# Hybrid attention block on one core: turning the probabilities ahead of the next scores in two attention steps of each pair

## The chip, the core and the metric

The kernel runs on one core of one Trainium2 chip. The metric is the device time of one execution in microseconds (us). TensorE (PE) does matrix products, VectorE (DVE) and ScalarE (ACT) work element by element, GpSimd (POOL) issues some transfers, and SyncE (SP) issues most of them. Each engine works through its own queue in order; semaphores tie the queues together.

## The reference

One layer of a decoder block on 512 tokens of width 1024, all in float32. The part that matters here is the attention: 8 heads of width 64, and with 512 tokens in blocks of 256 every query sees all earlier keys, so each head is plain causal attention with a relative bias:

```python
proj = h @ w_in                       # q, k, v, u_pool, u_conv, gate logits
logits = einsum(q, k) * scale + bias  # masked above the diagonal
probs = softmax(logits)
out = einsum(probs, v)
gates = sigmoid(g_logits + b_gate)    # 3 * 1024 columns
```

A pooling branch and a convolution branch (31 taps) are computed from the same projection; the three branches are gated and summed, projected, and followed by a SwiGLU feed-forward layer.

## The kernel before

**Numbers as two parts.** A float32 operand is split into a high and a low part of the faster type fp32r. ACT makes the high part (`w_hi`), DVE subtracts it and makes the low part (`w_lo`), and TensorE does three products where one would do (`mm3`, L1745 to L1747). One *unit* is 128 output columns: 8 blocks of the contraction times 3 products of 128x512, so 24 matmuls.

**Pairs of heads.** Heads are handled in four pairs, p = 0 to 3. Pair p has 2 + (5, 6, 6, 7)[p] units: q, k, and then gate columns. TensorE's queue alternates: unit j of the pair (step j), and after it the attention work of step j (`attention_step(p, j)`), which I call the slot of step j. The units are independent of the attention, so they are what TensorE does while DVE and ACT work on the softmax.

**Attention as eight items.** Item i = 4 * head + query tile has a row block of 128 queries and w = 128, 256, 384 or 512 keys. It goes through:

- `scores(p, i)`, TensorE, L1827 and L1828: two matmuls into bank 3 + i % 2; for i >= 2 they wait for `s_read`, that is until DVE has read item i - 2.
- `logits(p, i)`, DVE, L1265 and L1266: bias, scale and the row's extreme.
- `exp(p, i)`, ACT, L768: writes `prob[:, i % 2]` and the row sum.
- `normalise(p, g)`, DVE, L1273 and L1277: one reciprocal for items 2g and 2g + 1, then two scalings of `prob`, each signalling `p_ready`.
- `turn_probs(p, i)`, TensorE, L1837: i % 4 + 1 transposes of 128x128; they wait for `p_ready` of their own item. `prob` is the operand that is loaded as weights, so the wait stands before a weight load.
- `pT_hi_part` (ACT, L777) and `pT_lo_part` (DVE, L1283) take the turned tile away, in the next step.

In step j, DVE's queue holds, in this order: `w_lo` of the unit after next (L1128), the attention work of that step, and then, for pairs 0 to 2, convolution taps (L1252), four instructions for each of the steps listed in

```python
TAPS = ({1: 0, 2: 2, 3: 4, 6: 6}, {0: 8, 1: 10, 2: 12, 6: 14, 7: 16},
        {0: 18, 1: 20, 2: 22, 3: 24, 6: 26, 7: 28}, {})
```

Step 2 has taps in pairs 0, 1 and 2. Pair 3 has none. DVE's step 3 is logits of items 0 and 1 and `normalise(p, 0)`; its step 4 is logits of items 2 and 3, `pT_lo` of items 0 and 1, and `normalise(p, 1)`. In pair 3 (`last`) some LayerNorm work of the convolution branch stands between these, with waits of TensorE on `ln_dve`.

Of the kernel before, what the change touches and what calls it, by code (L numbers as in the profile page):

```python
# [156 lines left out]
def build(nc, x, x_cols, pre_mix_g, w_in, w_branch, w_out, w_ffn_in, w_ffn_out, vecs, post_mix_g, pre_ffn_g, post_ffn_g,  # L157
# [107 lines left out]
    with ExitStack() as ctx:  # L265
# [1476 lines left out]
        def _(pe):  # L1742
            def mm3(dst, a_hi, a_lo, b_hi, b_lo, start, stop, resumed=False):

                pe.matmul(dst, a_hi, b_hi, start=start, stop=False, skip_group_check=resumed)  # L1745
                pe.matmul(dst, a_hi, b_lo, start=False, stop=False, skip_group_check=resumed)  # L1746
                return pe.matmul(dst, a_lo, b_hi, start=False, stop=stop, skip_group_check=resumed)  # L1747
# [71 lines left out]
            def scores(p, i):  # L1819
                head, qt = divmod(i, 4)  # L1820
                w = (qt + 1) * P
                q = slice(qt * P, qt * P + P)
                if i >= 2:

                    pe.wait_ge(s_read, 8 * p + i - 1)

                pe.matmul(bank[3 + i % 2][:, 0:w], q_parts[:, head, q], k_hi2[:, head, 0:w], start=True, stop=False)  # L1827
                pe.matmul(bank[3 + i % 2][:, 0:w], q_parts[:, head, q], k_lo2[:, head, 0:w], start=False, stop=True)\  # L1828
                  .then_inc(s_full, 1)

            def turn_probs(p, i):
                qt = i % 4
                pe.wait_ge(p_ready, 8 * p + i + 1)
                if i >= 2:
                    pe.wait_ge(t_read, 8 * p + i - 1)
                for kb in range(qt + 1):
                    ins = pe.transpose(bank[5 + i % 2][:, kb * P:(kb + 1) * P],  # L1837
                                       prob[:, i % 2, kb * P:(kb + 1) * P], ident[:, :])
                ins.then_inc(t_full, 1)

            def attend(p, head):

                pe.wait_ge(t_read, 8 * p + 4 * head + 4)
                pe.wait_ge(vo_read, 3 * p + 1 + head)
                for kb in range(TOK):
                    q = slice(kb * P, SEQ)
                    pe.matmul(bank[7][:, q], v_parts[:, head, kb, :], pT_hi[:, kb, q], start=kb == 0, stop=False)  # L1847
                    ins = pe.matmul(bank[7][:, q], v_parts[:, head, kb, :], pT_lo[:, kb, q], start=False,  # L1848
                                    stop=kb == TOK - 1)
                ins.then_inc(vo_full, 1)  # L1850

            def attention_step(p, j):
                last = p == PAIRS - 1
                if last and j == 0:

                    pe.wait_ge(ln_dve, 1)
                    pe.wait_ge(t_read, 8 * p)
                    for n, part in enumerate((t1, t2)):
                        for c in range(2):
                            ins = pe.matmul(bank[5][:, :], mean_w[:, :], part[:, c, :], start=(n + c == 0),  # L1860
                                            stop=(n + c == 2))
                    ins.then_inc(ln_mm, 1)
                if last and j == 2:
                    pe.wait_ge(ln_dve, 3)
                    for n, part in enumerate((t1, t2)):
                        for c in range(2):
                            ins = pe.matmul(bank[6][:, :], mean_w[:, :], part[:, c, :], start=(n + c == 0),  # L1867
                                            stop=(n + c == 2))
                    ins.then_inc(ln_mm, 1)
                if j == 2:  # L1870
                    pe.wait_ge(acc_dve, FIRST_UNITS + 2 * p + 2)
                    if p == 0:
                        pe.wait_ge(v_kept, TOK)
                    scores(p, 0)
                    scores(p, 1)
                if j == 3:
                    scores(p, 2)
                    scores(p, 3)
                    if last:
                        pe.wait_ge(ln_dve, 4)  # L1880
                    turn_probs(p, 0)
                    turn_probs(p, 1)
                if j == 4:
                    scores(p, 4)
                    scores(p, 5)
                    turn_probs(p, 2)
                    turn_probs(p, 3)
                    if last:

                        pe.wait_ge(vo_read, 3 * p + 1)  # L1890
                        for t in range(TOK):
                            ins = pe.transpose(bank[7][:, t * P:(t + 1) * P], t3[:, 0, t * P:(t + 1) * P], ident[:, :])
                        ins.then_inc(ln_mm, 1)
                if j == 5:
                    if last:
                        pe.wait_ge(ln_dve, 5)
                    attend(p, 0)
                    scores(p, 6)
                    scores(p, 7)
                    turn_probs(p, 4)  # L1900
                    turn_probs(p, 5)
                if j == 6:
                    turn_probs(p, 6)
                    turn_probs(p, 7)
                    if last:

                        pe.wait_ge(vo_read, 3 * p + 2)
                        pe.wait_ge(ln_dve, 6)
                        for t in range(TOK):
                            ins = pe.transpose(bank[7][:, t * P:(t + 1) * P], t3[:, 1, t * P:(t + 1) * P], ident[:, :])  # L1910
                        ins.then_inc(ln_mm, 1)
                if j == 7:
                    if last:
                        pe.wait_ge(ln_dve, 7)
                    attend(p, 1)
                    if last:

                        pe.wait_ge(br_split, 1)
                        pe.wait_ge(pool_w_split, 2)
                        for c in range(2):  # L1920
                            mm3(bank[5 + c][:, :], pool_w_hi[:, c, :], pool_w_lo[:, c, :], t1[:, c, :],
                                t2[:, c, :], True, True).then_inc(br_mm, 1)

            def pair_steps(p):
                for j in range(pair_size(p)):
                    u = pair_first(p) + j
                    pe.wait_ge(lo_done, u + 1)
                    pe.wait_ge(*pair_unit_freed(p, j - RING))
                    unit(u % RING, bank[unit_bank(u)], h_hi, h_lo).then_inc(unit_done, 1)
                    if p and pair_size(p - 1) + j < PAIR_STEPS:  # L1930
                        attention_step(p - 1, pair_size(p - 1) + j)
                    attention_step(p, j)
# [257 lines left out]
```

## Time and profile before

| what | value |
|---|---|
| time, median of 3 runs | 698.02 us (697.25 to 698.41) |
| profiled execution, its own time | 697.11 us |
| span of that execution (first to last instruction) | 695.0 us |
| TensorE busy, share of the span | 687.5 us, 99% |
| VectorE busy | 548.4 us, 79% |
| ScalarE busy | 364.8 us, 52% |
| GpSimd busy | 234.4 us, 34% |
| mean granted TensorE clock | 0.998 of 2.4 GHz |

The profiled execution lies 0.91 us below the median of the runs, and 2.1 us of it lie outside the span. The page gives busy shares over the whole span; what a change in one stage does is read from that stage. The stage with the four pairs lies between about 68 and 267 us of the span.

### The profile page before, as it was taken

The numbers are of one execution on the slowest core, as the hardware profiler recorded it, in microseconds if no ns is written. First come the engines' busy times: TensorE is split into PE (matmuls) and PEld (weight loads), VectorE is DVE, ScalarE is ACT, GpSimd is POOL, SyncE is SP. The second block draws the span as 40 slices with busy tenths as digits, with TensorE's granted clock in tenths as the row PEclk, the third lists the DMA queues.
The fourth block names the chain that finished last, engine by engine and source line by source line (L and its number), as shares of the span: only waits on it lengthen the run. The fifth ranks groups of instructions, "written<-read, shape, count | busy, mean of one in ns | idle before, by whom it ended". The sixth has DMA issues, their size and how long they took to land.

```text
span 695.0 us, 10966 instructions
## 1 busy us (share of the span) xinstructions
PE 687.5 (99%) x3983; PEld 608.8 (88%) x3983; DVE 548.4 (79%) x801; ACT 364.8 (52%) x590; POOL 234.4 (34%) x206
## 2 busy tenths in 40 slices
PE   9999999999999999999999999999999999999996
PEld 7888888888888888888889999999999999888885
DVE  6584889778876666886479988888888787888997
ACT  7552555545546555233456555455445545656673
POOL 0845221222222000670224465556557640000123
PEclk9999999999999999999999999999999999999999
DMA  8534999989997523226302313312332234565563
GB/s 348 188 110 135 259 232 229 257 205 257 217 225 208 139 90 121 92 91 228 136 31 92 117 66 121 121 70 111 121 121 75 106 121 154 197 196 192 175 206 139
DMA packets 38562, 109.43 MB, mean 157 GB/s; under 512 B 4016, under 2 KB 4152, under 8 KB 38336
## 3 DMA queue, kind: packets, MB, share of 16 engines
q1 hardware_dynamic: 30512, 85.90, 35.6%
q0 software_dynamic: 8000, 23.07, 15.6%
q8 instruction: 21, 0.34, 0.2%
q14 instruction: 13, 0.11, 0.1%
q10 hardware_dynamic: 16, 0.00, 0.0%
HBM read 106.85 MB, written 25.19 MB: 190 GB/s over the span
## 4 chain that ended last, share of the span: by engine, by line
PE 99%; POOL 0%; DVE 0%; POOLq 0%; DVEq 0%; ACT 0%; issue 0%; ACTq 0%
PE bank L1745 31%; PE bank L1747 31%; PE bank L1746 31%; PE bank L1837 1%; PE bank L1827 1%; PE bank L1828 1%; PE bank L1848 1%; PE bank L1847 1%; PE bank L1976 1%; PE bank L1772 0%; PE bank L1761 0%; PE bank L1775 0%; PE bank L1778 0%; PE bank L1765 0%; PE bank L1860 0%; PE bank L1867 0%
## 5 line engine op out<-in xcount | busy, mean ns | idle before, releaser
L1745 PE MATMUL bank<-h_hi,w_hi 128*128 128x512 f32 (+1 forms) x312 | 118.2, 379 | 0.0
L1747 PE MATMUL bank<-h_hi,w_lo 128*128 128x512 f32 (+1 forms) x312 | 116.5, 374 | 0.0
L1746 PE MATMUL bank<-h_lo,w_hi 128*128 128x512 f32 (+1 forms) x312 | 116.4, 373 | 0.0
L1128 DVE TENSOR_TENSOR w_lo<-raw,w_hi 128x1024 fp32r<-128x1024 f32 x53 | 70.4, 1330 | 31.8 <-ACT w_hi L675 31.3
L1747 PEld LDWEIGHTS bank<-h_hi,w_lo 128*128 128x128 f32 x312 | 58.8, 188 | 10.6
L1745 PE MATMUL bank<-tm_hi,blk_hi 128*128 128x256 f32 x240 | 68.0, 283 | 0.0
L1746 PE MATMUL bank<-tm_lo,blk_hi 128*128 128x256 f32 x240 | 68.0, 283 | 0.0
L1747 PE MATMUL bank<-tm_hi,blk_lo 128*128 128x256 f32 x240 | 68.0, 283 | 0.0
L1746 PEld LDWEIGHTS bank<-h_lo,w_hi 128*128 128x128 f32 x312 | 58.8, 189 | 9.7
L1745 PEld LDWEIGHTS bank<-h_hi,w_hi 128*128 128x128 f32 x312 | 58.8, 188 | 9.5
L1568 DVE TENSOR_TENSOR blk_lo<-raw_pair,blk_hi 128x512 fp32r<-128x512 f32 (+1 forms) x40 | 60.4, 1509 | 8.4 <-ACT blk_hi L987 8.4
L987 ACT ACTIVATE blk_hi<-raw_pair 128x512 fp32r<-128x512 f32 (+1 forms) x40 | 33.7, 843 | 54.3 <-DVE raw_pair L1574 54.3
L1745 PE MATMUL bank<-w_hi,s_hi 128*128 128x512 f32 x154 | 60.0, 390 | 0.0
L1746 PE MATMUL bank<-w_lo,s_hi 128*128 128x512 f32 x154 | 59.9, 389 | 0.0
L1747 PE MATMUL bank<-w_hi,s_lo 128*128 128x512 f32 x154 | 59.9, 389 | 0.0
L632 POOL TENSOR_TENSOR w_sum<-raw_pair 128x512 f32<-128x512 f32 x20 | 29.1, 1453 | 87.4 <-DMA raw_pair<-in_w_ffn_in_dram 87.4
L1012 ACT ACTIVATE w_hi<-raw 128x1024 fp32r<-128x1024 f32 (+1 forms) x39 | 40.9, 1049 | 33.1 <-PE bank L1747 33.1
L1634 DVE TENSOR_TENSOR w_lo<-raw,w_hi 128x1024 fp32r<-128x1024 f32 (+1 forms) x39 | 49.0, 1257 | 9.9 <-ACT w_hi L1012 9.8
L675 ACT ACTIVATE w_hi<-raw 128x1024 fp32r<-128x1024 f32 x43 | 45.4, 1055 | 16.8 <-PE bank L1747 15.0
L1745 PEld LDWEIGHTS bank<-tm_hi,blk_hi 128*128 128x128 f32 x240 | 45.4, 189 | 0.0
L1746 PEld LDWEIGHTS bank<-tm_lo,blk_hi 128*128 128x128 f32 x240 | 45.4, 189 | 0.0
L1747 PEld LDWEIGHTS bank<-tm_hi,blk_lo 128*128 128x128 f32 x240 | 45.4, 189 | 0.0
(279 smaller groups left out, 1884.7 us busy)
## 6 DMA issues: line engine op xcount, KB each, us to landing
raw<-in_w_in_dram SPq DMA_DIRECT2D x41, 512.0 KB, 5.2
raw_pair<-in_w_ffn_in_dram SPq DMA_DIRECT2D x40, 512.0 KB, 3.9
comb<-in_w_ffn_out_dram POOLq DMA_DIRECT2D x30, 512.0 KB, 7.6
raw<-comb SPq DMA_DIRECT2D x20, 512.0 KB, 3.6
raw<-in_w_ffn_out_dram SPq DMA_DIRECT2D x15, 512.0 KB, 3.8
comb<-comb POOLq DMA_DIRECT2D x10, 512.0 KB, 4.6
raw<-in_w_branch_dram SPq DMA_DIRECT2D x8, 512.0 KB, 3.2
raw<-in_w_out_dram SPq DMA_DIRECT2D x8, 512.0 KB, 3.3
```

Of the source, the lines that this page charges most:

```text
L632: pool.tensor_tensor(w_sum[:, 0, :], m21, m22, ALU.add).then_inc(w_summed, 1)
L675: act.activation(w_hi[:, ring_slot(u, slot), :], raw[:, slot, :], ACT.Copy).then_inc(hi_done, 1)
L987: act.activation(dst, src, ACT.Copy).then_inc(blk_hi_done, 1)
L1012: act.activation(w_hi[:, down_slot(n), used], raw[:, u % RING, used], ACT.Copy).then_inc(hi_done, 1)
L1128: dve.tensor_tensor(dst, src_hi[0], src_hi[1], ALU.subtract).then_inc(lo_done, 1)
L1568: dve.tensor_tensor(dst, src, part.bitcast(F32), ALU.subtract).then_inc(blk_lo_done, 1)
L1634: dve.tensor_tensor(w_lo[:, down_slot(n), used], raw[:, u % RING, used], w_hi[:, down_slot(n), used].bitcast(F32), ALU.subtract).then_inc( ...
L1745: pe.matmul(dst, a_hi, b_hi, start=start, stop=False, skip_group_check=resumed)
L1746: pe.matmul(dst, a_hi, b_lo, start=False, stop=False, skip_group_check=resumed)
L1747: return pe.matmul(dst, a_lo, b_hi, start=False, stop=stop, skip_group_check=resumed)
L1827: pe.matmul(bank[3 + i % 2][:, 0:w], q_parts[:, head, q], k_hi2[:, head, 0:w], start=True, stop=False)
L1828: pe.matmul(bank[3 + i % 2][:, 0:w], q_parts[:, head, q], k_lo2[:, head, 0:w], start=False, stop=True)\
```

## The change

In the slot of step 3 TensorE turned the probabilities of items 0 and 1 after the scores of items 2 and 3; now it turns them first. In the slot of step 4 the same is done with the probabilities of items 2 and 3 and the scores of items 4 and 5. No instruction is added or removed, no transfer is touched, and no other engine's queue changes.

```diff
                 if j == 3:
-                    scores(p, 2)
-                    scores(p, 3)
                     if last:
                         pe.wait_ge(ln_dve, 4)
                     turn_probs(p, 0)
                     turn_probs(p, 1)
+                    scores(p, 2)
+                    scores(p, 3)
                 if j == 4:
+                    turn_probs(p, 2)
+                    turn_probs(p, 3)
                     scores(p, 4)
                     scores(p, 5)
-                    turn_probs(p, 2)
-                    turn_probs(p, 3)
                     if last:
 
                         pe.wait_ge(vo_read, 3 * p + 1)
```

## Rows read from the trace of the kernel before

**Rows 1.** The page, busy time: us, share of the span, instructions.

```profile
PE 687.5 (99%) x3983; PEld 608.8 (88%) x3983; DVE 548.4 (79%) x801; ACT 364.8 (52%) x590; POOL 234.4 (34%) x206
```

**Rows 2.** The waits of TensorE's matmul row, whole span: us, times, longest.

```profile
PE bank L1761 <- POOL ident L521: 1.5, 1, 1.5
```

**Rows 3.** The chain that ended last, pair 0, slot of step 3: start, us, what.

```profile
83.03 0.17 PE bank L1827
...
83.84 0.33 PE bank L1837 x3
84.17 0.23 PE bank L1745
```

**Rows 4.** Timeline, weight loads (PEld), pair 0, around the slot of step 3.

```profile
82.64 0.19 PEld L1827 LDWEIGHTS bank<-k_hi,q_parts 128*128 128x128 f32 x1
...
83.45 0.48 PEld L1837 LDWEIGHTS bank<-ident,prob 128*128 128x128 f32 x3
```

**Rows 5.** Timeline, DVE, pair 0: taps of step 2, then the two scalings of step 3.

```profile
77.39 2.73 DVE L1252 SCALAR_TENSOR_TENSOR conv_acc<-u_conv,half_dw,conv_acc 128x512 f32<-128x512 f32 x4
...
82.86 0.29 DVE L1277 TENSOR_SCALAR prob<-prob,row_inv 128x128 f32<-128x128 f32 x1
...
83.06 0.35 DVE L1277 TENSOR_SCALAR prob<-prob,row_inv 128x256 f32<-128x256 f32 x1
```

**Rows 6.** Timeline, pairs 1, 2, 3: step 3's scalings, first score; pair 1's next logits.

```profile
128.21 0.19 PEld L1827 LDWEIGHTS bank<-k_hi,q_parts 128*128 128x128 f32 x1
...
128.43 0.55 DVE L1277 TENSOR_SCALAR prob<-prob,row_inv 128x128 f32<-128x128 f32 x2
...
131.45 0.55 DVE L1266 CUSTOM_DVE_ANT_0 neg_logit<-bank,bias_h 128x384 f32<-128x384 f32 x1
...
179.16 0.19 PEld L1827 LDWEIGHTS bank<-k_hi,q_parts 128*128 128x128 f32 x1
...
179.37 0.55 DVE L1277 TENSOR_SCALAR prob<-prob,row_inv 128x128 f32<-128x128 f32 x2
...
230.36 0.55 DVE L1277 TENSOR_SCALAR prob<-prob,row_inv 128x128 f32<-128x128 f32 x2
...
232.49 0.33 PE L1827 MATMUL bank<-k_hi,q_parts 128*128 128x384 f32 x1
```

**Rows 7.** Timeline, pair 0, slot of step 4.

```profile
89.27 0.19 PEld L1827 LDWEIGHTS bank<-k_hi,q_parts 128*128 128x128 f32 x1
...
89.38 0.84 DVE L1277 TENSOR_SCALAR prob<-prob,row_inv 128x384 f32<-128x384 f32 x2
...
89.76 0.47 DVE L1277 TENSOR_SCALAR prob<-prob,row_inv 128x512 f32<-128x512 f32 x1
...
90.28 0.20 PEld L1837 LDWEIGHTS bank<-ident,prob 128*128 128x128 f32 x2
```

**Rows 8.** The chain, the seven transposes of step 4, pairs 0, 1 and 2.

```profile
90.12 0.82 PE bank L1837 x7
...
135.67 0.76 PE bank L1837 x7
...
186.62 0.80 PE bank L1837 x7
```

**Rows 9.** Timeline, pair 3, slot of step 0: a wait of TensorE on DVE.

```profile
212.48 1.23 DVE L1388 TENSOR_TENSOR t<-conv_acc,t 128x1024 fp32r<-128x1024 f32 x1 [0.40 <-ACT t L865]
...
213.75 0.77 PEld L1860 LDWEIGHTS bank<-t,mean_w 128*128 128x128 f32 x4 [0.41 <-DVE t L1388]
```

**Rows 10.** The chain, pair 3: four matmuls of 128x512 in step 0 and in step 2.

```profile
213.77 1.18 PE bank L1860 x4
...
225.84 0.91 PE bank L1867 x4
```

**Rows 11.** The chain, pair 0, step 5: a score of 384 columns behind a 128-column matmul.

```profile
97.61 0.23 PE bank L1827
```

**Rows 12.** Five us behind that wait: stretch, length, PE busy (instructions), granted clock, DMA share, GB/s.

```profile
213.00:218.00 5.00, 5.00 (x23) 1.00 0.93 144
```

## The prediction

> **What bounds the kernel now.** I read the page first. TensorE is busy for 687.5 us of a span of 695.0 [rows 1]. A share of 99% alone could hide waits, because a matmul's record is longer than its distance to the next one, so the second view is the list of waits: for the matmul row it knows a single one, 1.5 us at the very start [rows 2]. The third is the chain of work that ended last. It runs through TensorE almost from beginning to end, and it counts a 128x512 matmul at 0.23 us, its distance to the next. That is the view that shows small waits: a group there is longer than the same group elsewhere. The reader is to see that TensorE sets the end, that every instruction in its queue lies on the path, and that DVE and ACT matter only by what makes TensorE wait. An idle moment of TensorE in the pairs is paid in full, since what comes later (gating, projection, feed-forward) is the same unbroken queue.
>
> The fourth view is the timeline of the slots. There I compare two moments for each pair: when TensorE reaches the slot, and when the probabilities are ready.
>
> **Part 1: the reordering itself.** The same instructions run, so only the borders between them change. The slot of step 3 in pair 0 runs on the chain from 83.03 to 84.17: four score matmuls in 0.81 us, three transposes in 0.33, so 0.11 each [rows 3]. A short matmul costs extra to the one behind it, since the next weight load is not hidden: a 384-column score takes 0.23 us behind a 128-column matmul [rows 11] and 0.17 behind a 512-column one [rows 3]. A transpose takes 0.11 us, though, twice what 128 columns take in the 0.23/4 share of a 512-column matmul, and the unit's first matmul behind three transposes takes 0.23 like any other [rows 3]. So a transpose hides the next load. After the change the 384-column score (step 3) or the 128-column score (step 4) stands behind a transpose; I take 0 for all 8 slots. The upper bound is the 0.06 us of the two score rows in each of 8 slots, 0.5 us in all; no gain is possible here, because no score is followed by something longer than before. The Trainium skill ("TensorE: Matmul & The Clock Gate", section on LDWEIGHTS) puts a weight load at columns / 1.2 ns, 107 ns for 128 columns; the trace's own record of a load is 0.19 us. By the page a 0.11 us transpose hides the load and the term is 0; by the record 0.08 us would stick out in each of 8 slots, 0.64 us. The distance of the transposes, 0.11, agrees with the page, but the border of transpose and score is one that no row here shows.
>
> **Part 2: the wait in step 3.** In pair 0 TensorE's load for the slot's first score starts at 82.64 [rows 4], while its matmul begins on the chain at 83.03 [rows 3]: loads run one instruction ahead. The next load comes one 512-column matmul, 0.23 us, later: 82.87. After the change these are the places of the loads of item 0's tile and of item 1's first tile. Item 0 is scaled by 82.86 + 0.29 = 83.15, item 1 by 83.06 + 0.35 = 83.41 [rows 5]. A load follows its signal by 0.05 us: item 3 in step 4 was scaled at 89.76 + 0.47 = 90.23 and loaded at 90.28 [rows 7], and in pair 3 0.04 (212.48 + 1.23 = 213.71, load 213.75) [rows 9]. So item 0 is loaded at 83.20 and not 82.64 (0.56 late), and item 1 at 83.46 and not 82.87, 0.59 late. The second covers the first. Before, all this lay under the scores: the loads of the transposes came at 83.45 [rows 4], just when item 1 was ready. The cover was the 0.81 us of scores, and it is what the change takes away.
>
> How much of 0.59 is paid? Two rows show waits of this kind. In pair 3, step 0, the load at 213.75 had 0.41 us of idling before it [rows 9], where 0.04 is the rule between two loads of the big matmuls (distance 0.23, record 0.19); so it was 0.37 late, and the four matmuls took 1.18 us against 0.91 for the same four in step 2 [rows 10]: paid 0.27. In pair 0, step 4, the first load of item 3 would have come 0.11 after the one before it, about 90.17, and came at 90.28 [rows 7]; the seven transposes took 0.82 us against 0.76 in pair 1 [rows 8]: late by 0.11, paid 0.06. So 0.05 to 0.10 is absorbed, and a pair pays 0.49 to 0.54. I take 0.52.
>
> The other pairs: in pair 1 the two scalings end at 128.43 + 0.55 = 128.98, load at 129.03 against 128.21 + 0.23 = 128.44: late by 0.59. In pair 2 they end at 179.92, load at 179.97 against 179.39: 0.58 [rows 6]. These equal distances are no chance: in each pair DVE's steps 2 and 3 start from the k unit of that same pair and then hold the same work, 2.73 us of taps included [rows 5]. So an earlier shift of TensorE doesn't help the next pair. Pair 3 has no taps: its scalings end at 230.91, its slot starts at 232.49 [rows 6], 1.6 us later; it pays nothing, and its wait on `ln_dve` 4 (one more DVE instruction of 0.7 us behind the scalings) is met too. Three pairs: 3 x 0.52 = 1.56 us.
>
> **Part 3: the wait in step 4.** By the times of before the same would come again: the load due at 89.27, item 2 ready at about 89.81 (89.38 plus 0.43, the share of the 384-column scaling in the 0.84 of both) and item 3 at 90.23 [rows 7]. But TensorE arrives 0.52 later now, and DVE doesn't: in pair 0 it works without a pause from the taps to the scalings of step 4, whatever TensorE does. The first load is due at 89.79 and can go at 89.86: 0.07 late, absorbed. Item 3's is due 0.23 + 0.11 + 0.11 behind 89.79, at 90.24, and can go at 90.28: absorbed. So the first wait pays for the second, and the small waits that step 4 had before, 0.06 us in pair 0 and 0.04 in pair 2 [rows 8], go. Pair 1 (0.76, no wait before) and pair 3 have their scalings done before the slot. Term: -0.10 us.
>
> **Part 4: who is queued behind.** Behind TensorE's wait stand scores 2 and 3 and unit 4. The scores end 0.5 us later. In pair 1, where DVE comes back to them soonest, the slot ended 1.53 us behind its first load (84.17 less 82.64 in pair 0) [rows 3, 4], at 129.74, and will end at 130.26; DVE's logits of item 2 start at 131.45 [rows 6], 1.2 us later, and don't notice. ACT's gate of unit 3 waits for that unit's end, ahead of the slot: unchanged. The transposed tiles are there earlier, but ACT takes them behind its `w_hi`, so that earliness leads nowhere. Nothing on SP or POOL moves.
>
> **The sum.** 0 + 1.56 - 0.10 = +1.46 us: the span from 695.0 to 696.5, the profiled execution from 697.11 to about 698.6, the median from 698.02 to 699.5, +0.21%. With 0.49 and 0.54 it is 1.37 to 1.52; with runs scattering by some 0.3 us, 699.1 to 699.9 is the range of this case. A measurement of this kernel tells about 0.2%, 1.4 us, from no change, so the forecast stands right at the border.
>
> **The rivals.**
>
> *The second wait is paid as well.* If the scalings of step 4 moved with TensorE (DVE held up by the late scores or by ACT), item 3's load would be 0.5 us late again in pairs 0 and 2, where it has no margin [rows 7, 8]. Price 2 x 0.45 = 0.9 more, and the 0.10 isn't given back: about 700.5. Against it: the 1.2 us between scores and logits. Chance 0.12.
>
> *The borders cost.* 0.5 to 0.64 us of part 1 on top: 700.1. Chance 0.08.
>
> *Given back later.* Waits of TensorE after the stage that hang on something other than TensorE would shrink. The chain has few: 0.27 in pair 3, step 0 [rows 10], and less than 0.4 after that. If all went, 698.9. Against it: each hangs on DVE or ACT work that itself follows a TensorE result. Chance 0.07.
>
> *Not slower: the probabilities are in time.* It is decided at one place: if item 1's scaling ends at or before the moment at which its load is due, 0.59 us earlier than traced less the 0.10 that is absorbed, so some 0.5 us earlier relative to TensorE in pairs 0, 1 and 2, nothing is paid and at most the waits of step 4 go: 697.9. Pair 3 shows that it happens without taps. Against it: the same 0.58 to 0.59 in three pairs. Chance 0.06.
>
> *The clock.* TensorE now idles for 0.5 us three times. After the 0.41 us of idling before 213.75 the granted clock stayed at 1.00, the 2.4 GHz level [rows 9, 12]. Should it fall to 1.2 GHz for one unit of 24 matmuls behind each wait, 3 x 5.4 us more: 716. The Trainium skill (same page, "PE-mode transpose") says that transposes don't count as TensorE activity for the clock gate, and three of them now stand right behind the wait; at 0.33 us in three places, between whole units, I give it 0.02.
>
> That leaves 0.65 for the forecast.
>
> **How the numbers follow.** The range 698.3 to 700.7 takes in the forecast, both dearer cases but the clock, and the case that gives back; it leaves out "in time" and the clock, 0.08, and some scatter. Slower by over 0.2% (above 699.4) is rather more than half of the forecast's 0.65, plus 0.12, 0.08 and 0.02: 0.60. Faster by over 0.2% has no source, as all the waits that could go sum to under 1 us: 0.03. The rest, 0.37, is within 0.2%.
>
> **What the profile after would show.** In the list of waits, TensorE's load row with `prob` waiting for DVE L1277, three times about 0.5 to 0.6 us, near 82.6, 128.7 and 180.2, none near 233. On the chain, step 3's slot 1.6 to 1.7 us long in pairs 0 to 2 and 1.14 in pair 3. Step 4's seven transposes 0.76 us in every pair. DVE's scalings of step 4 in pair 0 at the same 89.38 as before. The k unit of pair 1 about 0.45 us later, that of pair 3 about 1.5. The prediction is wrong if step 4 shows waits on L1277 again, if the 384-column score behind the transposes takes 0.23, if a later wait shrinks, or if the granted clock falls.

## The result, and the profile after

The changed kernel takes 699.44 us (median of 18 runs, 698.66 to 700.26) against 698.03 us before (18 runs, 697.25 to 699.09): 1.41 us more, ratio 1.0019 with a 95% interval of 1.0012 to 1.0025. That is inside what I called "within 0.2%", by a hair; the interval leaves out 1, so the kernel is slower, but it doesn't decide on which side of 0.2%. The forecast was 699.5. In the experiments below two executions were far slower than all others (2436.66 us in run 5, and 975.9 us of the kernel before beside runs 8 to 10); the ratios leave them out, and without them no difference of medians would move by more than 0.06 us.

| | before | after |
|---|---|---|
| span of the profiled execution | 695.0 us | 697.3 us |
| TensorE busy | 687.5 us | 688.1 us |
| mean granted clock | 0.998 | 0.998 |

The list of waits of the changed kernel, TensorE's rows between 60 and 270 us (us in total, times, longest):

```profile
PEld bank L1837 <- DVE prob L1277: 1.8, 3, 0.6
PE bank L1837 <- DVE prob L1277: 0.5, 3, 0.2
PEld bank L1860 <- DVE t L1388: 0.4, 1, 0.4
```

The first row is new: three weight loads of `prob` waited for the scalings, 1.8 us in all, so 0.6 each. The second is the same waits as the matmul row sees them. It shows only 0.17 each, because the record of the matmul before reaches over most of the gap; whoever reads the matmul row alone finds a third of the loss. The last row was there before [rows 9]. TensorE has no other wait in this stretch.

The timeline of the changed kernel around the slot of step 3 in pair 0:

```profile
83.46 0.39 PE L1747 MATMUL bank<-h_hi,w_lo 128*128 128x512 f32 x1
83.47 0.17 DVE L1273 RECIPROCAL row_inv<-row_sum 128x2 f32<-128x2 f32 x1 [0.70 <-ACT prob L768]
83.67 0.55 DVE L1277 TENSOR_SCALAR prob<-prob,row_inv 128x128 f32<-128x128 f32 x2
...
84.01 0.46 PEld L1837 LDWEIGHTS bank<-ident,prob 128*128 128x128 f32 x3 [0.59 <-DVE prob L1277]
84.02 0.70 PE L1837 MATMUL bank<-ident,prob 128*128 128x128 f32 x3 [0.17 <-DVE prob L1277]
84.44 0.19 PEld L1827 LDWEIGHTS bank<-k_hi,q_parts 128*128 128x128 f32 x1
84.56 0.19 PEld L1828 LDWEIGHTS bank<-k_lo,q_parts 128*128 128x128 f32 x1
```

Item 0 is scaled at 83.67 + 0.29 = 83.96, its load starts at 84.01, 0.05 later, as forecast. The same instructions in this execution stand some 0.8 us later than in the one before, already ahead of the first reordered slot. The delay comes from the start, where one of the first products waited 1.1 us for `w_lo`, and has nothing to do with the change: in the ten experiments this slot starts anywhere between 83.26 and 84.29 us, whatever their order. So the span differs by 2.3 us and the medians by 1.4.

The chain that ended last shows what set the moment of that load. In the kernel before it stays on TensorE through this stretch. In the changed kernel it leaves TensorE at the end of pair 0's k unit, at 72.51, and comes back at the transposes (start, us, what; some pieces left out):

```profile
72.27 0.24 PE bank L1747
...
73.74 0.59 ACT k_hi L850
...
75.67 0.69 DVE k_lo L1379
...
76.39 1.23 DVE w_lo L1128
...
78.29 1.40 DVE conv_acc L1252 x3
...
80.94 1.14 DVE w_lo L1128
...
82.45 1.00 ACT prob L768 x4
...
83.67 0.30 DVE prob L1277
...
84.02 0.70 PE bank L1837 x3
```

So the load's time is fixed by the k unit of the same pair and by DVE's and ACT's work behind it, the taps of step 2 (L1252) among it.

The transposes and the first score of the slots on the same chain, pairs 0, 1 and 2:

```profile
84.02 0.70 PE bank L1837 x3
84.72 0.18 PE bank L1827
...
90.98 0.77 PE bank L1837 x7
91.74 0.06 PE bank L1827
...
130.06 0.70 PE bank L1837 x3
...
137.01 0.76 PE bank L1837 x7
...
181.50 0.70 PE bank L1837 x3
...
188.47 0.76 PE bank L1837 x7
```

and pair 3:

```profile
234.88 0.33 PE bank L1837 x3
235.21 0.18 PE bank L1827
...
241.46 0.77 PE bank L1837 x7
```

Three transposes take 0.70 us of the chain where they took 0.33 [rows 3], and the gap ahead of them adds 0.17 (the unit's last matmul ends at 83.46 + 0.39 = 83.85). Together 0.54 us in pair 0. Pair 3 shows 0.33. The seven transposes of step 4 take 0.76 or 0.77 everywhere; 0.82 and 0.80 are gone [rows 8]. The scores behind the transposes take 0.18 and 0.06 us, in pair 3 too, where nothing waits: no border costs more than 0.01.

How the lateness grows is read by comparing the same moment in both executions, the end of the last matmul ahead of the scores and transposes of a step (changed minus before, us):

| pair | step 3 | step 4 | step 5 |
|---|---|---|---|
| 0 | 0.81 | 1.32 | 1.26 |
| 1 | 1.28 | 1.80 | 1.77 |
| 2 | 1.78 | 2.31 | 2.27 |
| 3 | 2.23 | 2.20 | 2.22 |

The 0.81 is the start. From step 3 to step 4 each of the pairs 0, 1 and 2 adds 0.51 to 0.53, and pair 3 adds nothing; from step 4 to step 5 the three pairs give back 0.06, 0.03 and 0.04. (The slot of pair 0 by itself is 0.54 longer; 0.03 of it is gone by the next slot, and why was not looked into.) The four matmuls of step 2 in pair 3 stand at 228.06 against 225.84 [rows 10], +2.22, and to the end of the span nothing comes back. So the pairs added 2.22 - 0.81 = 1.41 us, which is the difference of the medians.

### The profile page after: what moved, and what is told of

It is laid out like the page before. It is cut to its first block, busy times and chain, and to the rows that moved or that the text cites. A ratio compares the mean times of both kernels' runs of the same rounds, so it can differ in the third digit from the quotient of the medians.

```text
span 697.3 us, 10966 instructions
## 1 busy us (share of the span) xinstructions
PE 688.1 (99%) x3983; PEld 608.0 (87%) x3983; DVE 549.5 (79%) x801; ACT 364.5 (52%) x590; POOL 234.9 (34%) x206
## 4 chain that ended last, share of the span: by engine, by line
PE 92%; DVE 3%; ACT 2%; DMA 1%; issue 1%; SPq 0%; DVEq 0%; POOLq 0%; POOL 0%; ACTq 0%
PE bank L1745 29%; PE bank L1747 29%; PE bank L1746 29%; PE bank L1837 1%; DVE w_lo L1128 1%; DVE conv_acc L1252 1%; DMA xg<-in_x_cols_dram 1%; ACT k_hi L850 1%; PE bank L1848 1%; PE bank L1827 1%; PE bank L1847 1%; PE bank L1828 1%; DVE k_lo L1379 1%; PE bank L1976 1%; ACT prob L768 0%
## 5 line engine op out<-in xcount | busy, mean ns | idle before, releaser
L1568 DVE TENSOR_TENSOR blk_lo<-raw_pair,blk_hi 128x512 fp32r<-128x512 f32 (+1 forms) x40 | 62.3, 1557 | 8.9 <-ACT blk_hi L987 8.8
```

Of the source, the lines that this page charges most:

```text
L1568: dve.tensor_tensor(dst, src, part.bitcast(F32), ALU.subtract).then_inc(blk_lo_done, 1)
```

## The experiments

Each was run beside the kernel before on the same chip (runs 1 to 3, 4 to 7 and 8 to 10 on one chip each), with 10 or 11 executions, run 9 with 5; differences are of medians, with the 95% interval of the ratio.

| run | median, us | minus before | ratio, 95% |
|---|---|---|---|
| 1: step 3 alone | 699.26 | +1.46 | 1.0020 (1.0011 to 1.0030) |
| 2: step 4 alone | 698.66 | +0.86 | 1.0010 (1.0001 to 1.0019) |
| 3: one score first | 698.25 | +0.45 | 1.0007 (0.9998 to 1.0016) |
| 4: before, short taps | 697.85 | +0.06 | 1.0002 (0.9993 to 1.0011) |
| 5: after, short taps | 697.54 | -0.25 | 0.9996 (0.9987 to 1.0006) |
| 6: before, memset ahead of scalings | 697.78 | -0.01 | 1.0000 (0.9991 to 1.0009) |
| 7: after, the same | 699.23 | +1.44 | 1.0024 (1.0015 to 1.0034) |
| 8: before, memset ahead of logits | 699.36 | +1.44 | 1.0019 (1.0010 to 1.0029) |
| 9: after, the same | 701.00 | +3.08 | 1.0046 (1.0032 to 1.0060) |
| 10: turn, score, turn | 698.15 | +0.23 | 1.0003 (0.9994 to 1.0012) |

**1 and 2: each half alone.** Run 1 reorders step 3 only, run 2 step 4 only; the other step stays as before.

```diff
 # run 1
                 if j == 3:
-                    scores(p, 2)
-                    scores(p, 3)
                     if last:
                         pe.wait_ge(ln_dve, 4)
                     turn_probs(p, 0)
                     turn_probs(p, 1)
+                    scores(p, 2)
+                    scores(p, 3)
 # run 2
                 if j == 4:
-                    scores(p, 4)
-                    scores(p, 5)
                     turn_probs(p, 2)
                     turn_probs(p, 3)
+                    scores(p, 4)
+                    scores(p, 5)
```

> Only the slot of step 3 is reordered; step 4 stays as before. My theory (the cost is TensorE's wait for the scaling of item 1 in pairs 0 to 2, and nothing else): the same +1.4 to +1.6 us as the whole change, 699.5; waits on DVE L1277 before a weight load three times, about 0.6 us each, and step 4's seven transposes at 0.76 us in pairs 0 to 2. Rival (each of the eight reordered slots costs a little at its borders): half of the change, about +0.7 us, and no difference between pairs 0 to 2 and pair 3.

> Only the slot of step 4 is reordered; step 3 stays as before. My theory: without the wait of step 3, TensorE arrives in step 4 before the scalings of items 2 and 3 are done in pairs 0 and 2 (loads due 0.56 and 0.54 us too early), pays 0.45 to 0.5 there and nothing in pairs 1 and 3, and loses the small waits of before: +0.8 us, 698.8. So the two swaps alone sum to more than the two together (+2.3 against +1.4). Rival (costs of borders, or costs that add up): 0 us here, as the whole change is then all step 3.

Step 3 alone costs what the whole change costs, +1.46, with the same three waits. Step 4 alone costs +0.86. The two sum to 2.3, the change itself is 1.4. The list of waits of run 2:

```profile
PEld bank L1837 <- DVE prob L1277: 1.3, 2, 0.7
```

Two waits, and the chain of run 2 shows where:

```profile
90.61 1.04 PE bank L1837 x7
91.66 0.06 PE bank L1827
...
136.38 0.77 PE bank L1837 x7
...
187.53 1.05 PE bank L1837 x7
```

In pairs 0 and 2, and none in pair 1. In pair 0 the unit's last matmul ends at 90.34 (its record is 89.95 + 0.39) and the next unit begins on the chain at 92.12, 1.78 us; before it was 1.28 (89.66 to 90.94). So 0.50 is paid there, near the 0.45 to 0.5 expected. The rival, that each reordered slot costs a little, falls: step 4's swap costs 0.86 by itself and nothing on top of step 3's. That the halves sum to more than the whole was written down before both were run.

**3 and 10: how much cover is enough.** Run 3 leaves one of the two scores of step 3 ahead of the turns; run 10 puts one turn between the scores.

```diff
 # run 3                            # run 10
                     scores(p, 2)
-                    scores(p, 3)
                     if last:
                         pe.wait_ge(ln_dve, 4)
                     turn_probs(p, 0)
+                    scores(p, 3)      # run 10: here
                     turn_probs(p, 1)
+                    scores(p, 3)      # run 3: here
```

> Step 3 in the order score of item 2, turns of items 0 and 1, score of item 3; step 4 as before. My theory: the first score (0.35 us) covers as much of the wait, so the load of item 1 is late by 0.25 and not 0.59, a pair pays 0.15 to 0.2, and step 4's small waits go: +0.4 us in all, 698.4. Rival (any turn ahead of a score costs a fixed sum): +1.4 us.

> Step 3 in the order score of item 2, turn of item 0, score of item 3, turn of item 1; step 4 as before. My theory: item 0's load is due at 83.04 in the times of before and can go at 83.20, 0.16 late, of which 0.10 is absorbed; item 1's comes behind both scores and is in time: +0.1 to +0.2 us, not to be told from before, and step 4's small waits stay or shrink. Rival (each turn ahead of a score costs): half of the change or more, +0.7 us.

(The two diffs are drawn together here.) The cost falls with the cover: +1.46 with none, +0.45 with 0.35 us of it, +0.23 when only item 0 is early. Run 3's interval holds 1 and doesn't hold the +1.4 of a fixed price (1.0020); run 10 can't be told from before by its time, and its chain in pair 0 shows 0.15 and 0.22 us for the three transposes that took 0.33, so 0.04 paid. The chain of run 3 shows the three transposes in pairs 0, 1 and 2:

```profile
83.87 0.52 PE bank L1837 x3
...
129.54 0.53 PE bank L1837 x3
...
180.72 0.53 PE bank L1837 x3
```

They are 0.19 to 0.20 longer than the 0.33 of before, 0.59 in the three pairs, and step 4's transposes give back 0.1 as in the whole change: 0.49, measured 0.45.

**4 and 5: taking the late work away.** Both orders with the convolution taps of step 2 computed on 8 of 512 columns in pairs 0, 1 and 2; the rest of that convolution work is left out, so these two kernels don't compute the layer. (The diff is shortened: inside `taps`, `n` takes the place of `SEQ` in the column ranges.)

```diff
-            def taps(first):
+            def taps(first, n=SEQ):
...
-                        taps(TAPS[p][j])
+                        taps(TAPS[p][j], 8 if j == 2 else SEQ)
```

> The kernel before, with the twelve convolution taps of step 2 (four in each of pairs 0, 1 and 2) computed on 8 of 512 columns; the rest of their work is left out. DVE's work of step 3 comes some 2.4 us earlier. My theory: TensorE sets the end, nothing waited there: 697.9 to 698.0, the same. It is the base for the next run. Rival (DVE is itself a bound here): faster by up to 7 us.

> The changed kernel, with the same twelve taps computed on 8 of 512 columns. My theory: the scalings of items 0 and 1 are done before TensorE reaches the slot of step 3, so the three waits go and the order costs nothing: as the previous run, within 0.2 us, 698.0. Step 4 keeps its scalings at their distance behind the taps of step 3 in pairs 0 and 2, which TensorE now reaches without the shift of 0.5 us: if these taps still end where they did, 0.45 us in each of the two would appear, but they start earlier, so none. Rival (the cost lies in the order itself, at the borders or in the weight loads): +1.4 us stays.

Without these taps the order costs nothing: -0.25 with an upper bound of 1.0006, against 1.0012 as the lower bound for the change. The old order gains nothing by it either, +0.06. The rival, that the order itself costs, is excluded, and so is the one that DVE is a bound. The -0.25 is somewhat better than the "within 0.2 us" expected; its interval holds 1, and nothing explains it. The timeline of run 5 in pair 0:

```profile
81.87 0.55 DVE L1277 TENSOR_SCALAR prob<-prob,row_inv 128x128 f32<-128x128 f32 x2
...
82.86 0.38 PEld L1837 LDWEIGHTS bank<-ident,prob 128*128 128x128 f32 x2
```

The scalings end at 82.42 and the load starts when TensorE comes to it, with no wait on its record. The three transposes take 0.33 on the chain and the score behind them 0.17. The scalings came less early than the 2.4 us expected: they start 1.39 us ahead of the slot (81.87 against 83.26) where they had started 0.17 ahead of it [rows 3, 5], so 1.2 us were gained, because the next `w_lo` on DVE now waits 0.80 us for ACT's `w_hi`. It was enough, since only 0.59 was missing.

**6 and 7: a memset that hid.** One more DVE instruction, between the logits and the scalings of step 3 in pairs 0 to 2.

```diff
                     logits(p, 0)
                     logits(p, 1)
+                    if p < PAIRS - 1:
+                        if p:
+                            dve.wait_ge(filler, p)
+                        dve.memset(t3[:, 1, :], 0.0).then_inc(filler, 1)
                     normalise(p, 0)
```

> The kernel before, with one more DVE instruction (a memset of 128x512, about 0.5 us) ahead of the scalings of step 3 in pairs 0 to 2. My theory: the 0.81 us of scores cover 0.5 of it less well than before: the loads are late by 0.28, a pair pays 0.2 in step 3, and in step 4 of pairs 0 and 2 another 0.3: +1.2 us, 699.2. Rival (the scalings have room before): +0.0.

> The changed kernel, with the same DVE instruction. My theory: nothing covers it any more, so step 3 pays the full 0.5 in each of three pairs on top of the change and step 4 nothing: +1.45 and +1.5, so +3.0 us, 701.0. Rival (the wait is set by something other than the scalings): +1.4 as the change alone.

Both expectations missed: -0.01 and +1.44, as if the memset were not there. The timeline of run 7 in pair 0 shows why:

```profile
82.56 0.48 DVE L1334 MEMSET t<- 128x512 f32 x1
83.21 0.17 DVE L1274 RECIPROCAL row_inv<-row_sum 128x2 f32<-128x2 f32 x1 [0.16 <-ACT prob L769]
83.41 0.55 DVE L1278 TENSOR_SCALAR prob<-prob,row_inv 128x128 f32<-128x128 f32 x2
```

The reciprocal still waits for ACT, 0.16 us where it waited 0.70. DVE stands idle there while ACT takes the two exponentials, and the memset filled that idle time. I had put the delay in the one place of the chain where DVE has room. The rival figures of these two expectations came true by this accident and not for their reasons, as the next two runs show: the chain to the scalings runs DVE (logits), ACT (exp), DVE (scalings), and only work in the parts that are full makes it later.

**8 and 9: the same memset where DVE is full.** Moved ahead of the logits.

```diff
+                    if p < PAIRS - 1:
+                        if p:
+                            dve.wait_ge(filler, p)
+                        dve.memset(t3[:, 1, :], 0.0).then_inc(filler, 1)
                     logits(p, 0)
                     logits(p, 1)
                     normalise(p, 0)
```

> The kernel before, with a DVE memset of 128x512 (0.48 us in the trace) ahead of the logits of step 3 in pairs 0 to 2, where DVE has no idle time to hide it, instead of ahead of the scalings. My theory: step 3's loads are late by 0.26 and a pair pays 0.17 to 0.21; in step 4 of pairs 0 and 2 the loads of item 3 are late by 0.39 and cost 0.25 more than before: +1.1 us, 698.9. Rival (TensorE has room for DVE in this step): 0.

> The changed kernel, with the same DVE memset in the same place. My theory: nothing covers it, so the full 0.48 is paid in each of three pairs on top of the change, and step 4 pays nothing: +1.4 and +1.45, +2.9 us, 700.7. Rival (the wait of the changed kernel is not set by DVE's and ACT's chain to the scalings): +1.4 as the change alone.

Now it counts. In the changed order it adds 3.08 - 1.41 = 1.7 us to the three pairs, 0.56 each by the medians, somewhat more than the 0.48 of its record. The trace says why: from the start of the `w_lo` ahead of it to the start of the scalings DVE takes 3.34 us in run 9 (80.64 to 83.98) and 2.81 in the changed kernel (80.86 to 83.67), so the memset delays the scalings by 0.53. In the old order it costs 1.44. The chain of run 8 in pairs 0, 1 and 2:

```profile
85.05 0.61 PE bank L1842 x3
91.61 1.05 PE bank L1842 x7
...
131.18 0.60 PE bank L1842 x3
137.71 0.76 PE bank L1842 x7
...
182.38 0.60 PE bank L1842 x3
188.94 1.05 PE bank L1842 x7
```

(L1842 is the transposes' line in that kernel.) 0.27 to 0.28 in each step 3 and 0.23 and 0.25 in step 4 of pairs 0 and 2 sum to 1.30. Step 3's share was expected at 0.17 to 0.21 a pair, from a load late by 0.26. The timeline of run 8 in pair 0 has the real lateness:

```profile
84.43 0.19 PEld L1833 LDWEIGHTS bank<-k_lo,q_parts 128*128 128x128 f32 x1
84.61 0.55 DVE L1278 TENSOR_SCALAR prob<-prob,row_inv 128x128 f32<-128x128 f32 x2
84.95 0.46 PEld L1842 LDWEIGHTS bank<-ident,prob 128*128 128x128 f32 x3 [0.34 <-DVE prob L1278]
```

Item 1's load was due two distances of 0.23 behind the last score's load, at 84.89, and could go 0.05 behind the end of the scalings, at 85.21: 0.32 late, 0.27 to 0.28 paid. In run 9, where step 3 absorbs the whole delay in front, step 4 takes 0.77, 0.76 and 0.76 in the three pairs: again the first wait pays for the second.

The experiments point to no version that beats the kernel before: its whole loss in these slots is the 0.10 us of step 4, which no run here can measure.

## Why the prediction was right

**The borders (0).** Right. Scores behind transposes took 0.18 and 0.06 us, and with the taps cut (run 5) the new order took no longer than the old. The rival of 0.5 to 0.64 us is excluded by these rows and by runs 4 and 5. Loads that don't wait follow each other at 0.11 to 0.12 us (84.44 and 84.56 above), though the record of each is 0.19. The Trainium skill ("TensorE: Matmul & The Clock Gate", section on LDWEIGHTS) puts a weight load at columns / 1.2 ns, 107 ns for 128 columns, and the trace agrees with it: the distance is what counts here, not the length of the record.

**The wait in step 3 (+1.56).** Right in place, cause and size. Three waits, on L1277, in pairs 0 to 2 and not in pair 3; 0.54 paid in the slot of pair 0 (0.51 to 0.53 from slot to slot) where 0.52 was taken. Run 1 shows that this step carries all of it, run 3 and run 10 that it shrinks with the cover, run 5 that it goes with the taps, and run 9 that it grows with DVE's chain.

**The wait in step 4 (-0.10).** Right, and the most telling part. Judged by the times of before, step 4's swap would cost 0.8 to 1 us, and alone it does (run 2, +0.86). Behind the wait of step 3 it costs nothing, since TensorE then arrives late enough, while DVE, which doesn't follow TensorE there, is where it was: its scalings of step 4 stand in the timeline of the changed kernel at

```profile
90.20 0.81 DVE L1277 TENSOR_SCALAR prob<-prob,row_inv 128x384 f32<-128x384 f32 x2
```

and less the 0.81 of the start that is the 89.38 of before [rows 7], within 0.01, as forecast. The transposes gave back 0.09, the slots from step 4 to step 5 0.13. The rival of 700.5 added the two waits. One premise of the forecast was wrong and did no harm: DVE does not work "without a pause" from the taps to these scalings. In both kernels the reciprocal ahead of them waits 0.35 us for ACT's exponentials, and in step 3 the same wait is 0.70. ACT there follows DVE's logits and not TensorE, so the conclusion stood; but it is this overlooked idle time in which the memset of runs 6 and 7 vanished.

**Who is queued behind.** Right: TensorE has no new wait but the three, and nothing was given back later (+2.22 at 228 us stayed). The granted clock behind the waits, from 84 to 86, 130 to 132 and 181 to 184 us, was 1.00, the 2.4 GHz level; the rival of 716 had nothing for it. Whether the transposes right behind the waits count as activity for the clock is not shown, since it never fell.

**Where I was off.** The absorbed part of a lateness was taken as 0.05 to 0.10, from two rows. The waits of this kind that followed lie at the low end: 0.59 cost 0.54, and in run 8 0.32 cost 0.27. This didn't matter for the sum, since 0.54 against 0.52 in three pairs is 0.06 us. And the chances: I gave slower by over 0.2% 0.60, and the ratio is 1.0019, just on the near side. The size was right; whether it falls above or below a line that it touches was a toss.

## What to carry to other kernels

TensorE is never idle here, and the order of two independent pieces in its queue cost nothing by itself and everything by what each waits for. So put first the piece whose inputs have been ready longest, and take the other's due time from the weight load, not from the matmul. Two swaps that each cost alone may cost only as much as the dearer, when the first wait shifts the engine that the second would have stopped; so don't sum waits by the times of before, walk them in order. And a delay put into a chain to test it must go where its engine is full: look for the idle time before the next instruction first.

## What the runs showed of the hardware

A wait before a weight load shows on the load row with its full length (0.59 us) and on the matmul row with 0.17 us only, while the chain pays 0.54; a lateness of 0.32 us (run 8) cost 0.27. A load starts 0.04 to 0.05 us after the DVE instruction that it waited for. Loads of 128 columns whose records are 0.19 us long start 0.11 to 0.12 us apart. A memset whose record is 0.48 us long delayed what stood behind it on DVE by 0.53 (run 9).
